# Three chunks in flight in the RWKV scan, and the 32 sample tokens as four column quarters in two projections

## What was changed

In the scan, chunk c is solved, chunk c+1 (`middle`) gets its levels 2 to 4, and chunk c+2 (`early`) gets its grams, masks and levels 0 and 1, all in one iteration; the loop starts at c = -2. `G` and `TB` get a third buffer and `NT` a second, in memory of `z` that is free then. The results of levels 0 and 1 and of levels 2 to 4 have PSUM regions and semaphores of their own. `masks` becomes `inverse_masks` (what level 0 needs, with only level 0 of `NT`) and `value_masks` (the rest). Where three matmuls for one half followed each other, the two halves now alternate.

In both projections the 32 sample tokens' columns are cut into four quarters, and each quarter's matmuls write another 32 partitions of PSUM: `quarters` in the input projection (128 columns each, for kvwg 128, 128 and 24), `project_samples` in the output projection (256 each). In the first, copies, norms and stores follow that layout (q of the sample tokens: 128 partitions with two heads instead of 32 with eight; four stores for q and for kvcs, three for kvwg). In the second, ACT copies the four quarters side by side into `osm`, and DVE adds once.

```diff
@@ input projection @@
+        quarters = {"q": [(128 * j, 128) for j in range(4)], "kvcs": [(128 * j, 128) for j in range(4)],
+                    "kvwg": [(0, 128), (128, 128), (256, 24)]}
...
                         for c in range(KC):
-                            last = nc.tensor.matmul(out, hT[:, c, a * P:a * P + m], w[:, s % NW, c, 0:b],
-                                                    start=(c == 0), stop=(c == KC - 1))
+                            if a == 4:
+                                for j, (at, wd) in enumerate(quarters[kind]):
+                                    last = nc.tensor.matmul(quarter_psum(i)[TSM * j:TSM * j + TSM, 0:wd], hT[:, c, TPR:T],
+                                                            w[:, s % NW, c, at:at + wd], start=(c == 0), stop=(c == KC - 1))
...
@@ scan, DVE @@
-                for c in range(-1, NCH - 1):
-                    masks(c + 1)
+                for c in range(-2, NCH - 1):
+                    early, middle = c + 2, c + 1
+                    if early < NCH:
+                        inverse_masks(early)
+                    if 0 <= middle < NCH - 1:
+                        level(middle, 2)
+                    if early < NCH:
+                        value_masks(early)
...
@@ scan, PE @@
+                for c in range(-2, NCH):
+                    early, middle = c + 2, c + 1
+                    inverse = 0 <= middle < NCH - 1
+                    if early < NCH:
+                        grams(early)
+                    if c >= 0:
+                        solve_right(c)
+                    if inverse:
+                        level_x(middle, 2)
+                    if 0 <= middle < NCH:
+                        token_major(middle, 0)
                     if c >= 0:
                         solve(c)
-                    if c < NCH - 1:
-                        level_x(c + 1, 0)
+                    if inverse:
+                        level_t(middle, 2)
+                    if early < NCH:
+                        level_x(early, 0)
                     if c >= 0:
                         outputs(c)
+                    if inverse:
+                        level_x(middle, 3)
+                    if early < NCH:
+                        level_t(early, 0)
+                    if 0 <= c < NCH - 1:
+                        state(c)
+                    if inverse:
+                        level_t(middle, 3)
+                    if early < NCH - 1:
+                        level_x(early, 1)
+                    if 0 <= middle < NCH:
+                        token_major(middle, 1)
+                    if inverse:
+                        level_x(middle, 4)
+                    if early < NCH - 1:
+                        level_t(early, 1)
+                    if 0 <= middle < NCH:
+                        token_major(middle, 2)
+                    if inverse:
+                        level_t(middle, 4)
...
@@ output projection @@
+                def project_samples():
+
+                    pe.wait_ge(x1_ready, 8)
+                    for c in range(KC):
+                        for j in range(4):
+                            last = M(PS[TSM * j:TSM * j + TSM, 0:256], mT[:, c, TPR:T],
+                                     wo[j // 2][:, c, 256 * (j % 2):256 * (j % 2) + 256], start=(c == 0), stop=(c == KC - 1))
+                    last.then_inc(out_mm, 1)
...
+                        if i == 4:
+                            act.wait_ge(out_mm, 9)
+                            for j in range(4):
+                                A(osm[:, 256 * j:256 * j + 256], PS[TSM * j:TSM * j + TSM, 0:256], ACT.Copy).then_inc(osm_out, 1)
...
+                    if i == 4:
+                        dve.wait_ge(osm_out, 4)
+                        V.tensor_tensor(x1[0:TSM, 4, :], x1[0:TSM, 4, :], osm[:], ALU.add).then_inc(x1_ready, 1)
```

More of the change, by code:

```diff
@@ L429, in levels, with late, steps, last_step @@
             return LV if c < NCH - 1 else 1
+        EARLY = 2
+        def late(l):
+            return int(l >= EARLY)
+        def steps(c, l):
+            return (LV - EARLY) * c + l - EARLY + 1 if late(l) else EARLY * c + l + 1
+        def last_step(c):
+            return levels(c) - 1
         def parity(ap, l, odd):
@@ L637, in _ @@
                         V.tensor_tensor(S[:], S[:], psS, ALU.add).then_inc(s_out, 1)
-                        dve.wait_ge(s_out, c + 1)
-                    for l in range(1, levels(c + 1)):
-                        level(c + 1, l)
-                        if l == 1 and c >= 0:
-                            center(c)
-                center(NCH - 2)
+                    if 0 <= middle < NCH - 1:
+                        level(middle, 3)
+                    if c >= 0:
+                        center(c)
+                    if early < NCH - 1:
+                        level(early, 1)
+                    if 0 <= middle < NCH - 1:
+                        level(middle, 4)
+                    if c >= 0:
+                        dve.wait_ge(s_out, c + 1)
                 dve.wait_ge(u_out, NCH)
@@ L734, in _ @@
                         A(Yt[:, c], psY, ACT.Copy).then_inc(y_out, 1)
-                    if c < NCH - 1:
-                        for l in range(1, levels(c + 1)):
-                            level(c + 1, l)
-                        act.wait_ge(tok_mm, 3 * (c + 2))
-                        A(tok[(c + 1) % 2], psTok, ACT.Copy).then_inc(tok_out, 1)
+                    if 0 <= middle < NCH - 1:
+                        level(middle, 3)
+                    if early < NCH - 1:
+                        level(early, 1)
+                    if 0 <= middle < NCH - 1:
+                        level(middle, 4)
+                    if 0 <= middle < NCH:
+                        act.wait_ge(tok_mm, 3 * (middle + 1))
+                        A(tok[middle % 2], psTok, ACT.Copy).then_inc(tok_out, 1)
                 act.wait_ge(root_in, 5)
@@ L783, in grams @@
                     for pr in range(4):
+                        for k2 in range(2):
+                            for h in halves:
+                                M(psG[h, k2, pr], BK[h, pr, k2, ts], AR[h, pr, :, ts], start=True, stop=True)
+                    if c:
+                        pe.wait_ge(t_out[0], steps(c - 1, 1))
+                    for pr in range(4):
                         for h in halves:
-                            for k2 in range(2):
-                                M(psG[h, k2, pr], BK[h, pr, k2, ts], AR[h, pr, :, ts], start=True, stop=True)
                             last = M(psN[h, pr], AR[h, pr, 0, ts], BK[h, pr, 0, ts], start=True, stop=True)
@@ L838, in solve @@
                                 M(psU0[h, pr], SAT[h, pr, 0], cst["eye2"][h, :], start=True, stop=False)
+                        for h in halves:
                             last = M(psU0[h, pr], g[h, 1, pr, 0], tk[h, 0, pr], start=False, stop=True)
                     last.then_inc(u0_mm, 1)
-                    if c < NCH - 1:
-                        token_major(c + 1, 0)
+                def solve(c):
+                    l = last_step(c)
+                    pe.wait_ge(t_out[late(l)], steps(c, l))
                     pe.wait_ge(u0_out, c + 1)
```

217 lines of the change are left out of this document (131 added, 86 removed).

## What the kernel has to compute

```python
z = rms_norm(x, norm1) @ w_in            # one projection, columns split among the branches
q = rms_norm(z[..., OFF_Q:OFF_KVC])      # per head; kv rows and branch gates likewise
# RWKV: per head, state S is 64 x 64
def step(s, inp):
    r_t, w_t, k_t, v_t, a_t, b_t = inp
    sa = einsum('bhij,bhj->bhi', s, a_t)
    s = s * w_t[:, :, None, :] + sa[..., None] * b_t[:, :, None, :] + v_t[..., None] * k_t[:, :, None, :]
    return s, einsum('bhij,bhj->bhi', s, r_t)
...
x1 = x + merged @ w_out                  # output projection
h = rms_norm(x1, norm2)                  # then routing and experts
```

## The kernel as it stood

| | us |
|---|---|
| runs shown (3) | median 1819.52 (1818.88 to 1820.55) |
| the profiled execution | 1820.29 |
| its span, first to last instruction | 1818.6 |

### Its profile

One profiled execution on the slowest core, in us unless ns is written; L12 is line 12 of the kernel. 1 busy time (PEld: TensorE's weight loads), 2 busy tenths in 40 slices (PEclk: granted clock), 3 DMA queues, 4 the chain that ended last, 5 costly groups with the idle time before them and its releaser, 6 DMA issues. The chain is left out here.

```text
span 1818.6 us, 26138 instructions
## 1 busy us (share of the span) xinstructions
PE 1342.2 (74%) x10496; PEld 835.6 (46%) x10496; DVE 515.0 (28%) x1010; ACT 261.3 (14%) x534; POOL 194.7 (11%) x253
## 2 busy tenths in 40 slices
PE   6999832588885584885438999991798878788782
PEld 4874411477774463552227888451233323333230
DVE  2003378543326353662330111114011101111013
ACT  1000413011111131541000000110111101101110
POOL 0000242000000420211210000002111111101100
PEclk9999955688878696998668999995898989989896
DMA  6021000300001744343524116111899999999984
GB/s 273 19 95 44 37 11 0 74 3 3 2 3 52 240 145 129 100 145 88 171 103 166 70 70 266 70 56 64 321 406 409 407 406 408 409 415 412 410 346 153
DMA packets 82366, 318.15 MB, mean 175 GB/s; under 512 B 25285, under 2 KB 52966, under 8 KB 67566
## 3 DMA queue, kind: packets, MB, share of 16 engines
q1 hardware_dynamic: 66302, 287.15, 41.1%
q0 software_dynamic: 11344, 25.19, 4.3%
q10 hardware_dynamic: 4608, 4.20, 0.7%
HBM read 302.96 MB, written 25.59 MB: 181 GB/s over the span
## 5 line engine op out<-in xcount | busy, mean ns | idle before, releaser
L1830 PE MATMUL PS<-m_hT,second 128*128 128x272 f32 x512 | 125.2, 398 | 22.6 <-DMA m_wb<-in_w_branch 22.6
L1830 PEld LDWEIGHTS PS<-m_hT,second 128*128 128x128 f32 x512 | 98.9, 193 | 43.6 <-issue 22.8
L2245 DVE TENSOR_TENSOR e_g<-e_g,PS 64x512 f32<-64x512 f32 x32 | 22.1, 690 | 331.1 <-ACT e_g L2211 331.1
L244 PE MATMUL PS<-p_hT,p_w 128*128 128x272 f32 (+2 forms) x448 | 105.7, 399 | 6.1 <-DVE p_hT L300 6.1
L2156 PE MATMUL PS<-first,e_xs 128*64 128x512 f32 x352 | 89.2, 664 | 23.1 <-DMA first<-in_w_exp_up 22.4
L2156 PE MATMUL PS<-second,e_xs 128*64 128x512 f32 x352 | 87.2, 652 | 24.4 <-DMA second<-in_w_exp_up 23.7
L244 PEld LDWEIGHTS PS<-p_hT,p_w 128*128 128x128 f32 (+2 forms) x448 | 84.0, 188 | 27.4 <-issue 6.9
L2156 PE MATMUL PS<-e_w,e_xs 128*64 128x512 f32 x320 | 78.9, 650 | 22.0 <-DMA e_w<-in_w_exp_up 21.9
L251 PE MATMUL PS<-p_w,p_hT 128*128 128x512 f32 (+3 forms) x240 | 88.4, 529 | 0.0
L1847 PE MATMUL PS<-second,m_mT 128*128 128x512 f32 (+1 forms) x160 | 71.2, 605 | 1.9 <-DVE m_mT L1927 1.9
L988 POOL DMA_DIRECT2D c_raw<-in_cmp_pool x48 | 35.8, 748 | 328.5 <-issue 325.4
(11 more groups left out here) (489 smaller groups left out, 2186.3 us busy)
## 6 DMA issues: line engine op xcount, KB each, us to landing
first<-in_w_exp_gate SPq DMA_DIRECT2D x11, 2048.0 KB, 28.1
first<-in_w_exp_up SPq DMA_DIRECT2D x11, 2048.0 KB, 31.9
first<-in_w_exp_down SPq DMA_DIRECT2D x11, 2048.0 KB, 23.2
second<-in_w_exp_gate SPq DMA_DIRECT2D x11, 2048.0 KB, 27.5
second<-in_w_exp_up SPq DMA_DIRECT2D x11, 2048.0 KB, 32.0
second<-in_w_exp_down SPq DMA_DIRECT2D x11, 2048.0 KB, 23.3
e_w<-in_w_exp_gate SPq DMA_DIRECT2D x10, 2048.0 KB
e_w<-in_w_exp_up SPq DMA_DIRECT2D x10, 2048.0 KB
```

The lines of the kernel that those rows point to most:

```text
L244: last = nc.tensor.matmul(out[:, n], w[:, s % NW, c, a:a + m], hT[:, c, n * TH:n * TH + TH], start=(c == 0), stop=(c == KC - 1))
L1830: M(gate_ps(k, n), wg[:, j % 2, k, c, :], hT[:, c, ns], start=(c == 0), stop=(c == KC - 1))
L2245: V.tensor_tensor(g[:, b, :], g[:, b, :], psU, ALU.mult).then_inc(h_out, 1)
```

## Timing with the edit

New time over old: 0.9491, so faster.

| | before, us | changed, us |
|---|---|---|
| median of 4 runs on one chip | 1819.20 (1814.97 to 1820.55) | 1725.53 (1721.83 to 1730.80) |
| the profiled execution | 1820.29 | 1730.80, the longest of the four |

The ratio is 0.9491, 95% interval 0.9467 to 0.9515: 93.7 us less, where 86 were forecast.

What follows compares the result with a forecast made beforehand. PE work bounds the input projection; a chain of PE, ACT and DVE waits bounds the scan. Savings 67.8 + 10.4 + 7.8 = 86.0 took 1820.3 to 1734.3; forecast median 1734 us, range 1718 to 1766.

Steps and rivals of the forecast that it cites:

- Iteration 15.0: Scan, full iteration: 400 instructions at 29.7 ns (11.9 us), grams 2.6, friction 0.5; together 15.0 us.
- The start, 29.5 us from the first gram to U0: Scan start: copy of U0 of chunk 0 at 372.0, before at 372.55; the longer start gains nothing.
- The sixth iteration 22.8: Scan: 15.0 us plus sample states 5.4, their copy 0.5 and 1.9 for grams at low clock; 22.8 us.
- The last two chunks, 11.0 and 7.4: Scan end: chunk 7 takes 10.5 + 0.5 us without grams and two level steps; chunk 8 takes 7.4 us.
- Input projection 10.4: Input projection: column quarters save 5.2 us each in q and kvcs, nothing in kvwg; 10.4 us earlier.
- Output projection 7.8: Output projection: sample matmuls fall from 13.92 to 4.0 us, copies and addition are added; turn 7.8 us earlier.
- The rival of the bank: Scan: halves writing one PSUM bank wait for one another, 59.4 ns an instruction, 29.2 us an iteration; about 1836, chance 0.01.
- The rival of quarters that gain nothing: Both projections: quarters run one after the other or lose their gain in switching; 1754 us, chance 0.06.
- 1754: Scan rival: DVE's or ACT's answers come late, six 0.5 us waits show, iteration 18 us instead of 15; chance 0.13.
- 1757: Scan rival: the clock falls in every iteration for some 7 us, costing 3.5 us each; chance 0.12.

## Review

### Why the prediction was right

The mechanism held at each step; the sizes were off by 7.6 us in all.

- *Iteration 15.0.* It is 13.88. The grams take 2.24 us (383.63 to 385.87), not 2.6; the other 400 instructions 11.64, 29.1 ns each, not 29.7. The 0.5 us of friction, added because a cover of 0.95 us against a wait of 0.74 looked thin, is zero. The covers are thin indeed (the masks end at 374.82, 0.41 us before PE's `level_x` at 375.23 reads them), but what is covered costs nothing. Five iterations: 5.6 us of the error. The split of the masks seems needed for it: with the 1.22 us of the other 1024 columns of `NT` (L676, at 376.45) ahead of level 0, the masks would end some 0.8 us late (an estimate from these two numbers; no run has it).
- *The start, 29.5 us from the first gram to U0.* It is 27.3. Level 1 follows level 0 after 2.8 us (337.02 to 339.86), not 3.5; the grams of chunk 1 at half clock take 3.8, not 4.4; from the grams of chunk 2 to the copy it is 3.4, not 4.3. Iteration -1 takes 9.0 us (346.87 to 355.87), as forecast (9.1).
- *The sixth iteration 22.8.* It is 21.2: sample states 4.74 (taken 5.4), their copy 0.54, grams at the low clock 4.3 instead of 2.24. Where the clock falls was right, and the two runs with the states elsewhere show that 128 of them in a row are what lowers it there.
- *The last two chunks, 11.0 and 7.4.* They are 11.24 and 8.04: here nothing stands between the steps of one chunk, and the waits for ACT and DVE show. I had put too little for them.
- *Input projection 10.4.* 10.5, by units of 1.95 (estimated 1.85) and nothing to be seen from kvwg. That the two agree to 0.1 is chance: the first gram comes between 341.2 and 342.5 in the kernels with the old projection and between 330.9 and 333.1 in those with the new one (the quarters in a row left out).
- *Output projection 7.8.* 8.1 up to the turn, 6.8 up to the logits. From ACT's square to the turn it is 3.2 us (1125.64 to 1128.83), as taken. What failed is that the sum ends at the turn, with all behind it taken as unchanged: the faster matmuls leave PE idle for 3.4 us ahead of the turn, and the turn and the logits behind it run at 0.50.

The rival of the bank is out: both halves write the same columns, and four instructions of them take 0.117 us. That is the measurement against the Trainium skill's "Different row tiles cannot access same PSUM bank simultaneously" (TensorEngine Tiling (Array Packing), section Restrictions and Gotchas): no such cost shows here, where the two halves write different partitions of those columns. Two row tiles on the same partitions are in no run. The rival of quarters that gain nothing needs them in a row, as the run that puts them so shows. What decided between the forecast and 1754 or 1757 was whether any answer is late by a microsecond: the run with four products ahead of the masks makes one late by 1.32 and lands at 1744.

How much of the 10 us a chunk lost was waiting, and how much clock? By the earlier trace rows PE was idle 34.4 us in some 7.8 chunks, 4.4 each. A mean clock of 0.83 means that it was 0.50 for about a third of the time, which at half speed costs at most 31.6 us, some 4 a chunk (an estimate from the same row, with instructions at half speed there, 53 ns against 29). So the clock cost no more than the waiting, and 1.5 us or more are left for the tails of short groups. The run with products ahead of the masks shows that the waiting and the clock go together.

### What to carry to other kernels

Where a chain of small steps hands over between engines, put steps of other chunks between them until PE's rows carry no idle time, and judge each answer by when it is needed, not by the load of its engine. A short wait can cost more than its own length through the clock behind it, so look at the granted clock of the microseconds that follow. Four column groups gain their full factor only if their instructions take turns: 1.95 us against 5.96. Small sparse instructions belong in small groups among dense ones: 24 of them left the clock at 1.00 here, 128 in a row did not.

### What the runs showed of the hardware that I had not expected

- Once the stream is full, an instruction on half of the array costs the same with 64, 32 or 8 moving columns: 29 ns at 1.00 (0.117 us for four; 0.70 / 24 for the sample states). Four level_t instructions at 0.50 took 0.213 us, 53 ns each, so this floor goes with the clock. The Trainium skill, TensorE: Matmul & The Clock Gate, section Back-to-back issue gap, has about 60 cycles for anything up to 64 columns. The trace comes near it: 29 ns, the mean over two halves that run beside each other, are 70 cycles of 2.4 GHz. By this the next gain in the scan would lie in fewer instructions, not in narrower ones.
- Whether the two halves take turns matmul by matmul or by two or three makes no difference (13.88 us both). With eight matmuls of one column quarter in a row most of the overlap is gone (5.96 us against 1.95).
- A wait of 1.32 us in 16.9 was followed by 3 us at 0.50 in an iteration. And PE busy every moment with 32-column steps stayed at 0.50 from 350 to 362 in the run with turnings at the start, while the same steps ran at 1.00 in the changed kernel: in these two runs such a stretch has the clock that the work ahead of it left.
- A quarter alone costs its share of columns, no less: its instructions start 109 and 216 ns apart for 128 and 256 columns, where 512 columns on as many partitions take 434. In turns, four of 128 columns take 0.109 us together, as long as one alone.
